# Six stages of a hybrid encoder: handing over from one stage to the next

## The edit

The feed-forward's hidden blocks live in a ring of ten slots that all stages share; output passes take blocks 0 to 4, 5 to 9, 10 to 14 and 15 to 21. Blocks 20 and 21 are worked tile by tile, each tile followed by its output pass. A norm becomes a list of small steps (eight squares with their sums, a finish, eight products) that are taken one or a few at a time between other work. Each stage becomes a generator that the stage before advances: it loads its first weights, and works its first projections on tiles 0 to 2, before the last tile's norm has been finished. In the first stage every chunk of x's first tile has its own semaphore, two of the first three weight loads wait for tiles of x, and norms and projections alternate by tile. The third tile's output projection of attention moves from the last head pair to the stage's end. The diff, cut to its core:

```diff
-GROUPS = [5, 5, 4, 4, 4]
-GMAX = 5
+NSLOT = 10
+TAILJ = 20
...
+        self.slots = self.alloc([128, NSLOT, SEQ], BF16)
+        self.slot_t = [[T() for _ in range(NT)] for _ in range(NSLOT)]
...
-    def phase_begin(self):
-        self.off = self.arena_base
-        if getattr(self, "pre_norm_lasts", None):
-            self.phase_lasts = self.pre_norm_lasts
-            self.pre_norm_lasts = None
-        else:
-            self.phase_lasts = [self.P.ops[e][-1] for e in ("pe", "act", "dve") if self.P.ops[e]]
-        for e in ("pe", "act", "dve"):
-            self.P.pending[e].extend(self.phase_lasts)
+    def start_next(self):
+        self.need = next(self.nxt) if self.nxt is not None else None
+
+    def pull(self, tmax, cnt=99):
+        while cnt > 0 and self.need is not None and self.need <= tmax:
+            self.need = next(self.nxt, None)
+            cnt -= 1
...
-                                 self.sem_x[t], writes=[self.x_t[c][t]]))
-            for op in grp:
-                op.dma_val = grp[-1].dma_val
+                                 self.sem_x0[c] if t == 0 else self.sem_x[t], writes=[self.x_t[c][t]]))
+            self.x_last.append(grp[-1])
+            if t > 0:
+                for op in grp:
+                    op.dma_val = grp[-1].dma_val
...
+    def nS(self, n, t, c):
+        k = self.sq_cnt % self.NSQ
+        self.sq_cnt += 1
+        self.sq_of[c] = k
+        self.act(self.sq[k], self.xT[:, c, t * TT:(t + 1) * TT], AF.Square, [self.x_t[c][t]], [self.sq_t[k]])
+
+    def nM(self, c, sb=6):
+        k = self.sq_of[c]
+        self.mm(sb, self.psum[sb], self.ones, self.sq[k], c == 0, c == NCH - 1, [self.sq_t[k], self.const_t])
+
+    def nF(self, sb=6, rb=7):
         r = self.rs_cnt % 2
         self.rs_cnt += 1
-        self.act(self.rs[r], self.psum[NB_], AF.Ln, [self.ps_t[NB_]], [self.rs_t[r]], scale=1.0 / D, bias=EPS)
-        self.act(self.psum[RB], self.rs[r], AF.Exp, [self.rs_t[r]], [self.ps_t[RB]], scale=-0.5)
+        self.act(self.rs[r], self.psum[sb], AF.Ln, [self.ps_t[sb]], [self.rs_t[r]], scale=1.0 / D, bias=EPS)
+        self.act(self.psum[rb], self.rs[r], AF.Exp, [self.rs_t[r]], [self.ps_t[rb]], scale=-0.5)
+
+    def nA(self, n, t, c, rb=7):
+        tsl = slice(t * TT, (t + 1) * TT)
+        self.stt(self.hT[:, c, tsl], self.xT[:, c, tsl], self.cvcol(CV_GAIN + n * 8 + c), self.psum[rb],
+                 ALU.mult, ALU.mult, [self.x_t[c][t], self.ps_t[rb], self.cv_t], [self.h_t[c][t]])
+
+    def norm_ops(self, n, t, sb=6, rb=7):
+        def sm(c):
+            self.nS(n, t, c)
+            self.nM(c, sb)
+        ops = [lambda c=c: sm(c) for c in range(NCH)]
+        ops.append(lambda: self.nF(sb, rb))
+        ops += [lambda c=c: self.nA(n, t, c, rb) for c in range(NCH)]
+        return ops
+
...
+    def last_tile(self, n, chunk, micro, sb=6, rb=7):
+        t = NT - 1
+        per = (len(micro) + 6) // 7 if micro else 0
+        todo, out = [], []
+
+        def roll(k):
+            while todo and k > 0:
+                if len(out) == 2:
+                    self.nM(out.pop(0), sb)
+                self.nS(n, t, todo[0])
+                out.append(todo.pop(0))
+                k -= 1
+
         for c in range(NCH):
+            chunk(c)
+            if n is None:
+                continue
+            for _ in range(per):
+                if micro:
+                    micro.pop(0)()
+            todo.append(c)
+            if len(micro) <= NCH + 1:
+                roll(2)
+        if n is None:
             return
+        while micro:
+            micro.pop(0)()
+        roll(NCH)
+        self.pull(-1)
+        self.pull(2, 1)
+        while out:
+            self.nM(out.pop(0), sb)
+        self.nF(sb, rb)
+        for c in range(4):
+            self.nA(n, t, c, rb)
+        self.pull(2, 2)
+        for c in range(4, 8):
+            self.nA(n, t, c, rb)
+        self.pull(2)
...
+        if first_phase:
+            for j in range(3):
+                load_win(j, extra=[self.x_last[j - 1]] if j > 0 else ())
+        else:
+            load_win(0)
+            yield -1
+            load_win(1)
...
+        if not first_phase:
             for t in range(NT):
+                yield t
+                if t == 0:
+                    load_win(2)
+                U_(0, t)
+                yield t
+                G_(0, t)
+            load_win(3)
+            load_wout((0, 1))
...
+            squares(0)
+            sums(0)
+            squares(1)
+            U(0, 0)
+            U(1, 0)
+            sums(1)
+            squares(2)
+            U(0, 1)
+            U(1, 1)
+            sums(2)
+            squares(3)
+            U(2, 0)
+            U(2, 1)
+            sums(3)
+            sq_last = P.ops["pe"][-1]
+            U(0, 2)
+            U(1, 2)
+            U(0, 3)
+            U(1, 3)
+            U(2, 2)
+            U(2, 3)
+            load_wout(range(0, 10), [sq_last])
+        plan = {5: range(0, 5), 10: range(5, 10), 15: range(10, 15)}
+        for j in range(3 if first_phase else 1, TAILJ):
+            UG(j)
+            if j in plan:
+                for t in range(NT):
+                    for c in range(NCH):
+                        OUT(plan[j], t, c)
+            if not first_phase and j <= 4:
+                load_wout((2 * j, 2 * j + 1))
+            if 5 <= j and j + 5 < NF and j < 17:
+                load_wout((j + 5,))
+        rows = range(15, NF)
+        nn = self.next_norm
+        self.start_next()
+        for t in range(NT):
+            micro = self.norm_ops(nn, t - 1) if nn is not None and t > 0 else []
+            for j in range(TAILJ, NF):
+                for f in (U_, G_):
+                    f(j, t)
+                    for _ in range(2):
+                        if micro:
+                            micro.pop(0)()
+            if micro:
+                micro.pop(0)()
+            if t == NT - 1:
+                self.pull(-1)
+            if t < NT - 1:
+                for c in range(NCH):
+                    OUT(rows, t, c)
+                    if micro:
+                        micro.pop(0)()
+                    if nn is None:
                         self.store_tile(c, t)
+            else:
+                def chunk(c):
+                    OUT(rows, NT - 1, c)
+                    if nn is None:
+                        self.store_tile(c, NT - 1)
+                self.last_tile(nn, chunk, micro)
...
+        for x in range(6):
+            t, which = seq0[x]
+            yield t
+            if x == 0:
+                load_pair(2)
+            if x >= 1:
+                after(x - 1)
+            P1(0, t, which, 2 * (t % 2) + which)
+        yield 99
         conv_bias(0)
-        for t in range(NT):
-            b0 = 4 * (t % 2)
-            P1(0, t, 0, b0)
-            P1(0, t, 1, b0 + 1)
-            for j in range(4):
-                V(0, 4 * t + j, b0 + 2 + j % 2)
-            P2(0, t, b0)
+        V(0, 0, 4)
+        V(0, 1, 5)
+        after(5)
+        for kt in range(2, 8):
+            V(0, kt, 4 + kt % 2)
+        P1(0, 3, 0, 2)
+        V(0, 8, 4)
+        V(0, 9, 5)
+        after(6)
+        P1(0, 3, 1, 3)
+        for kt in range(10, 14):
+            V(0, kt, 4 + kt % 2)
+        after(7)
+        V(0, 14, 4)
+        V(0, 15, 5)
...
-                if i2 == 7 and last2 and t2 < 3:
+                if i2 == 7 and last2 and t2 < 2:
...
+        nn = self.next_norm
+        self.start_next()
+        self.pull(-1)
+        micro = []
+        if nn is not None:
+            micro = self.norm_ops(nn, 0, 6, 7) + self.norm_ops(nn, 1, 4, 5)
         for c in range(NCH):
+            out_chunk(2, c, c % 4)
+            for _ in range(3):
+                if micro:
+                    micro.pop(0)()
+        if nn is not None:
+            micro += self.norm_ops(nn, 2, 6, 7)
+        self.last_tile(nn, lambda c: out_chunk(3, c, c % 4), micro, 4, 5)
...
-        XB(0)
-        GM(0)
+        for f, need in ((lambda: XB(0, (0,)), 0), (lambda: XB(0, (1,)), 1), (lambda: GM(0), 1), (lambda: GM(1, (0,)), 2)):
+            yield need
+            if need == 0:
+                load_w(2)
+            f()
+        yield 99
         CONV(0)
-        self.rmsnorm_tile(n, 3, 4, 5)
+        GM(1, (1,))
         BD(0)
-        GM(1, (0,))
         XB(1)
-        GM(1, (1,))
...
+        for t in range(1, NT):
+            micro = self.norm_ops(nn, t - 1, *((6, 7) if t % 2 else (4, 5))) if nn is not None else []
+            if t < NT - 1:
+                for c in range(NCH):
+                    ochunk(t, c)
+                    for _ in range(3):
+                        if micro:
+                            micro.pop(0)()
+            else:
+                self.last_tile(nn, lambda c: ochunk(NT - 1, c), micro, 4, 5)
...
-        subs = [lambda: self.ffn(0, 0), lambda: self.attention(1), lambda: self.ffn(1, 2),
-                lambda: self.ffn(2, 3), lambda: self.lru(4), lambda: self.ffn(3, 5)]
```

(160 more changed lines are left out.)

122 lines of the change are left out of this document (33 added, 89 removed).

## The program it belongs to

```python
def rms_norm(x, gain):
    y = xf * lax.rsqrt(jnp.mean(xf * xf, axis=-1, keepdims=True) + NORM_EPS)
    return (y * gain.astype(jnp.float32)).astype(x.dtype)

def swiglu_ffn(h, w_in, w_out):                 # hidden width 2816 = 22 blocks of 128
    gate, up = jnp.split(h @ w_in, 2, axis=-1)
    return (jax.nn.silu(gate) * up) @ w_out
...
x = x + 0.5 * swiglu_ffn(rms_norm(x, norm_ffn_pre[layer]), ffn_pre_w_in[layer], ffn_pre_w_out[layer])
h = rms_norm(x, norm_mix[layer])
if layer % N_MIXERS == 0:
    x = x + chunked_relpos_attention(h, ...)    # banded attention, 16 heads, q and k RMS-normalised
else:
    x = x + rglru_block(h, ...)                 # projections, width-4 conv, gates, scan, gelu gate
x = x + 0.5 * swiglu_ffn(rms_norm(x, norm_ffn_post[layer]), ffn_post_w_in[layer], ffn_post_w_out[layer])
```

## Where the time went without the edit

| What | Before |
|---|---|
| Time, median of 3 runs | 2831.87 us (2831.3 to 2833.02) |
| The profiled execution's time | 2833.39 us |
| Its span, slowest core | 2831.8 us |
| TensorE (PE) busy | 2618.3 us, 92%, 12224 matmuls |
| VectorE (DVE) busy | 1270.8 us, 45% |
| ScalarE (ACT) busy | 769.7 us, 27%, with 33 table loads of 1283 ns |
| GpSimd (POOL) busy | 347.1 us, 12% |
| TensorE idle before its matmuls | 210.0 us |
| Mean granted TensorE clock by core | 0.967 to 0.975 |

### One profiled run, no edit

The page is one execution under the profiler, slowest core; times in us unless marked ns, Lnnn a source line. Parts: engine busy times, 40 slices in busy tenths (PEclk is TensorE's granted clock), DMA queues, the critical chain, the costliest instruction groups (busy, mean ns, idle before and its releaser), DMA issues.

```text
span 2831.8 us, 31043 instructions; the slowest of 8 cores (2818.3 to 2831.8 us)
## 1 busy us (share of the span) xinstructions
PE 2618.3 (92%) x12224; PEld 1096.3 (39%) x12224; DVE 1270.8 (45%) x1979; ACT 769.7 (27%) x1123; POOL 347.1 (12%) x340
## 2 busy tenths in 40 slices
PE   4999999788888899999998999999878879999999
PEld 1444444333333234444443444444323334444443
DVE  3234334655555453433445243244568854324444
ACT  4110111455556542011113201111356633110010
POOL 0100000011111100000000000000047731000000
PEclk9999999899999899999998999999989999999999
DMA  5522220110001113122211421221101014122214
GB/s 142 79 33 36 32 45 10 32 27 19 16 16 27 16 20 63 30 38 38 38 23 18 65 37 30 38 38 23 23 12 28 17 27 67 30 45 38 38 23 119
DMA packets 56099, 105.88 MB, mean 37 GB/s; under 512 B 4624, under 2 KB 5776, under 8 KB 55952
## 3 DMA queue, kind: packets, MB, share of 16 engines
q0 software_dynamic: 44288, 83.90, 18.8%
q1 hardware_dynamic: 11664, 19.99, 2.5%
HBM read 179.37 MB, written 8.39 MB: 66 GB/s over the span
## 4 chain that ended last, share of the span: by engine, by line
PE 84%; DVE 7%; ACT 5%; POOL 1%; issue 1%; SPq 1%; DMA 1%; ACTq 0%; DVEq 0%; POOLq 0%
PE ps L289 84%; ACT arena L298 5%; DVE arena L301 4%; POOL arena L305 1%; DVE arena L305 1%; SPq L327 1%; DVE arena L312 1%; DVE arena L572 0%; DMA arena<-xT 0%; DVE arena L309 0%; ACT ps L298 0%; DMA arena<-attn_wout 0%; POOL arena L312 0%; ACT L298 0%; DMA arena<-lru_wout 0%
## 5 line engine op out<-in xcount | busy, mean ns | idle before, releaser
L289 PE MATMUL ps<-arena 128*128 128x512 bf16 (+7 forms) x12224 | 2618.3, 378 | 210.0 <-ACT arena L298 91.8
L289 PEld LDWEIGHTS ps<-arena 128*128 128x128 bf16 (+3 forms) x12224 | 1096.3, 101 | 1731.5 <-issue 256.4
L298 ACT ACTIVATE arena<-ps 128x512 bf16<-128x512 f32 (+5 forms) x680 | 444.5, 660 | 1768.6 <-PE ps L289 1727.2
L305 DVE TENSOR_TENSOR arena<-arena,ps 128x512 bf16<-128x512 bf16 x352 | 242.2, 688 | 953.9 <-PE ps L289 953.9
L301 DVE SCALAR_TENSOR_TENSOR arena<-ps,arena 128x512 f32<-128x512 f32 (+3 forms) x688 | 503.3, 732 | 220.2 <-PE ps L289 218.4
L298 ACT ACTIVATE arena<-arena 128x512 bf16<-128x512 f32 (+4 forms) x322 | 231.1, 741 | 197.2 <-PE ps L289 110.5
L305 POOL TENSOR_TENSOR arena<-arena 128x512 bf16<-128x512 f32 (+2 forms) x112 | 195.1, 1753 | 393.9 <-PE ps L289 266.7
L438 POOL DMA_DIRECT2D arena<-ffn_win x88 | 62.7, 712 | 1265.7 <-PE ps L289 1264.9
L301 DVE SCALAR_TENSOR_TENSOR arena<-arena,ps 128x512 bf16<-128x512 f32 x192 | 128.5, 743 | 52.5 <-ACT ps L298 52.5
L305 DVE TENSOR_TENSOR arena<-arena 128x512 bf16<-128x512 bf16 (+3 forms) x188 | 87.7, 478 | 94.3 <-ACT arena L298 92.5
L444 POOL DMA_DIRECT2D arena<-ffn_wout x88 | 47.3, 556 | 430.4 <-PE ps L289 429.8
(11 more groups left out here) (20 smaller groups left out, 83.9 us busy)
## 6 DMA issues: line engine op xcount, KB each, us to landing
arena<-ffn_win POOLq DMA_DIRECT2D x88, 512.0 KB, 5.9
arena<-ffn_wout POOLq DMA_DIRECT2D x88, 256.0 KB, 7.9
arena<-xT SPq DMA_DIRECT2D x32, 256.0 KB, 11.3
outT<-arena SPq DMA_DIRECT2D x32, 256.0 KB, 3.6
arena<-attn_win POOLq DMA_DIRECT2D x8, 768.0 KB, 9.0
arena<-lru_win POOLq DMA_DIRECT2D x8, 512.0 KB, 5.7
arena<-bias_tab SPq DMA_DIRECT2D x8, 256.0 KB, 2.7
arena<-attn_wout POOLq DMA_DIRECT2D x8, 256.0 KB, 5.5
```

Source lines behind the costliest of these rows:

```text
L289: self.P.op("pe", lambda e: e.matmul(out_ap, lhsT, rhs, start=start, stop=stop), reads=reads, writes=[self.ps_t[bank]])
L298: self.P.op("act", lambda e: e.activation(out=out, in_=in_, func=func, **kw), reads=reads, writes=writes)
L305: self.P.op(eng, lambda e: e.tensor_tensor(out=out, in0=in0, in1=in1, op=op), reads=reads, writes=writes)
```

## A guess before measuring

TensorE was taken to bound the kernel; 63 us at the handovers and 20 us at the start, against about 5 us of new waits, gave 78 us and a likeliest time of 2754 us, range 2734 to 2779 us.

## On the chip

Run time went down by 3.0%.

| What | Before | After |
|---|---|---|
| Time, median of 4 runs | 2831.59 us | 2750.91 us |
| Ratio of the comparable runs, 95% interval | | 0.9697 (0.9644 to 0.9751) |
| Span of the profiled execution, slowest core | 2831.8 us | 2737.1 us |

What follows compares the result with a forecast made beforehand.

Steps and rivals of the forecast that it cites:

- The handovers: Where one stage hands over to the next: 16 + 8 + 15 + 6 + 18 = 63 us recovered over five handovers.
- the handover into attention: Going into attention, 293 matmuls are 50 us of 77, an excess of 27 us; 18 us of it recovered.
- between the feed-forwards: Between second and third feed-forward, 87 matmuls are 19 us of 39, an excess of 20 us; 16 us recovered.
- out of attention: At the end of attention, 113 matmuls are 25 us of 38, an excess of 13 us; 8 us recovered.
- around the recurrence: Excess of 25 us going into the recurrence and 8 us coming out; 15 and 6 us recovered.
- The step that failed: Handover into attention: projections of the first three tiles go in front of the last norm, within the 18 us recovered.
- The feed-forward bodies: Steady feed-forward stretch: TensorE busy 451.84 of 452.00 us, 219 ns a matmul; no term of the change worth anything there.
- The start: Before 52.7 us: earlier squares and delayed weight loads let about six 16-matmul blocks (3.5 us each) run, gaining 20 us.
- The tails: Tile-wise tails: about 5 us of new waits, as sums sit behind squares that share ScalarE with the SiLUs.
- The way to a slower kernel: Five handovers: each of 120 interleaved squares holds TensorE near 0.7 us, losing 84 us, about 2838 us; slower: 0.05.
- The sum: Whole kernel: 78 us gained from handovers and start, less the tail waits; likeliest time 2754 us.

## Looking back

### Why the prediction was right, and which of its terms were not

**The main cause.** The kernel became 94.7 us faster by the spans (0.9697 in the timed runs) because TensorE stops far less where stages meet (59.7 us), no longer waits for output banks inside the feed-forwards (23 us), and starts earlier (14.0 us). Two causes were shown alone, each in the kernel before: handing out the eight products of a norm one by one takes 2835.56 to 2804.73 us, and four banks in place of two for the output passes take 2835.79 to 2807.34 us. In the changed kernel, putting the products back into a lump raises the span from 2737.1 to 2801.7 us. The earlier start was not run by itself.

**The handovers: right in sum, wrong one by one.** The forecast let the five handovers from stage to stage recover 63 us. With both traces cut where the same number of matmuls has started, they gave 59.7 us, and attention and the recurrence themselves gave back 1.9. The mechanism was the one named, idle time and the lower clock behind it. But each term was off: 18 was forecast for the handover into attention and 5.9 measured, 16 against 23.5 between the feed-forwards, 8 against 11.9 out of attention, 15 against 13.5 and 6 against 5.0 around the recurrence.

- *Into attention.* The step that failed took the projections drawn ahead as work without waits of its own. Drawn query and key projections need a copy on VectorE and squares on GpSimd before their sums, and TensorE, which takes its matmuls in order, waited 8.6 us in four pieces for GpSimd there and idled 18.6 us in the stretch, against 21.2 before the change. With the value projections put between, as before the change, but drawn ahead too, this handover took 92.59 us in place of 110.44, against 116.31 before the change: 23.7 us gained and not 5.9.
- *Between the feed-forwards.* The forecast read an excess of 20 us from a stretch of 39 us with 87 matmuls, and counted on four fifths of it. In that stretch the eight products of a norm, issued in one lump ahead of the output evictions, stop TensorE for 3.98 us, twice, with shorter waits and slow matmuls around them; it holds 12.44 of the 12.59 us that TensorE idled there. All of the 20 us came back, and some 3 more, which slower matmuls outside the stretch had cost: 501 matmuls took 131.56 us before and 108.11 after.

**What does the work in the handovers.** The forecast counted the spreading of the norms and the projections drawn ahead together. They are not alike: with none of the next stage's projections drawn ahead the changed kernel loses some 7 to 17 us, which the spread of its runs hardly clears; with the products lumped, 64.6. Working the last two blocks tile by tile is worth nothing that the span shows: with them worked like the others it is 2737.1 us too. Handing out the products one by one gave 29.7 us of the handovers in the kernel before. What remains of the 59.7 us was not run part by part; it holds the norms that no longer follow after the last output pass.

**The feed-forward bodies: a term of 23 us that was called zero.** The forecast said that no term of the change is worth anything where TensorE is busy 451.84 of 452.00 us. That share hid the loss: in the trace each matmul's record lasts about 0.38 us (the mean is 378 ns) while the next one starts 0.216 us later, so that a wait of 0.15 us between two starts leaves no gap between the records. The number beside it told it: 219 ns for each matmul, where the kernel before itself worked 882 matmuls in the 190.00 us from 100 to 290 us (215 ns) and only 812 in the 180.00 us from 300 to 480 (222 ns), both at a busy share and a clock of 1.00. The changed kernel has 215.7 ns (108.09 us for 501). The 3 ns are in the output passes that add up four hidden blocks at a time (the passes of four rows), whose evictions came 1.90 us apart for two groups that take 1.73, because two banks do not come back sooner; with four banks alone, in the kernel before, the first such stretch fell from 188.42 to 183.46 us, and the kernel's time from 2835.79 to 2807.34 us. Passes of five and seven blocks leave two banks time enough; the bodies and the end gained 5.0, 4.6, 5.3 and 8.1 us. The Trainium skill, "TensorE: Matmul & The Clock Gate", section "Wait — 56ns, not 53.3ns?", gives 215.7 ns from start to start for 512 columns at 2.4 GHz. This trace agrees, and by that figure the 219 ns could be read as a loss ahead of the change.

**The start: 20 forecast, 14.0 measured.** About six blocks of 16 matmuls were expected to run before 52.7 us, when the kernel before begins its steady work. TensorE at the start of the changed kernel, in order of time (start, length, count, idle time before):

```profile
21.32 13.94 PE L294 MATMUL ps<-arena 128*128 128x512 bf16 x40 [2.10 <-DVE arena L306]
38.75 0.38 PE L294 MATMUL ps<-arena 128*128 128x512 bf16 x1 [3.49 <-DVE arena L306]
```

ScalarE:

```profile
28.55 4.27 ACT L303 ACTIVATE arena<-arena 128x512 bf16<-128x512 f32 x8 [8.07 <-DMA arena<-xT]
32.84 1.28 ACT L303 ACT_TABLE_LOAD   x1
35.24 1.28 ACT L303 ACT_TABLE_LOAD   x1
36.53 0.60 ACT L303 ACTIVATE arena<-ps 128x512 f32<-128x512 f32 x1
```

By 38 us there are two blocks (32 matmuls, and eight sums among the 40), and by 52.7 us four: 90 matmuls have started, 24 of them sums. ScalarE could not square x's second tile before it had landed, at 28.55 us. Two table loads and the first SiLUs then stand in its order ahead of the norm's finish at 36.53 us, and TensorE waits 3.49 us for the products. Behind this wait, from 43.2 to 47.2 us, the granted clock was 0.51, and only 11 matmuls ran. The DMA engines were busy for 0.99 of the time from 21 to 36 us, so the landing of x bounds how early this can begin.

**The tails.** 5 us of new waits were forecast behind squares that share ScalarE with the SiLUs. Between the feed-forwards there are none: 204 matmuls ran in 44.39 us without a wait, and the ScalarE table loads (1.28 us each) that fall there cost TensorE nothing. The way to a slower kernel that the forecast named, a wait at each of the sums, did not come about.

**The sum.** 78 us were forecast, 94.7 measured by the spans: the bodies (+23) and the missing tail loss (+5) outweigh the start (-6) and the handovers (-5). That the time came out so close, 2750.91 us for a forecast of 2754, is in part luck: these errors partly cancel, and the median lies 12 us above the two lowest runs (2738.45 and 2738.65 us). By the lowest runs the gain was some 15 us larger than forecast.

### What to carry to other kernels

Before calling a stretch full, divide its time by its matmuls: a busy share of 1.00 can hide a wait behind every group, and the number to hold it against is the best spacing that the same trace shows. Where one engine both empties another's banks and does block work, hand the block work out in pieces between the evictions; in this kernel that paid where outputs used two banks, and nothing where they used four (94.22 us out of attention with the lump, 94.53 without). When work is moved ahead to fill a gap, take along the work that covered its own chain.

### What the hardware showed that was not expected

What a stop costs afterwards is not fixed. Between the feed-forwards of the kernel before, 12.6 us were idle, and most of 10.9 more went to matmuls at a granted clock that averaged 0.92 over the stretch. With four banks in the other output passes, the two waits of 3.98 us stay there and 13.7 us are idle, but the clock averaged 0.99 and the same 501 matmuls were busy for 112.52 us in place of 118.97:

```profile
1477.06:1603.26 126.20, 112.52 (x501) 48.34 (x500) 58.18 (x86) 38.95 (x63) 9.00 (x16) 0.99 0.28 42
```

What decides between the two the runs do not show. With the stops gone the clock was 1.00. Out of attention it rose from 0.94 to 1.00, and out of the recurrence from 0.95 to 1.00.

At the start of the changed kernel ten matmuls filled 3.50 us (26.7 to 30.2), while the row of that stretch shows a granted clock of 1.00 and no wait:

```profile
26.70:30.20 3.50, 3.50 (x10) 1.23 (x9) 0.00 (x0) 1.65 (x4) 0.72 (x1) 1.00 0.94 235
43.20:47.20 4.00, 3.95 (x11) 1.46 (x11) 0.01 (x1) 1.88 (x2) 0.00 (x0) 0.51 0.41 150
```

Most of them start 0.427 us apart, twice the 0.216 us of the full clock, just as in the stretch from 43.2 to 47.2 us, whose clock is 0.51. The trace's first clock record is a rise to the full clock at 30.08 us; ahead of it there is none, and the view counts this as 1.00. So these matmuls ran at the lower of the two levels, and the 1.00 there was not measured.
